# Expert stage of a mixture-of-experts layer: another order for turning the input and for the gated values

## What was changed

TensorE turns the input of tile j + 2 at the end of tile j, ahead of the chunk (3, 1) at place 11, where it turned the input of tile j + 1 at the start of tile j. ScalarE makes the leading part of that input ahead of Silu instead of behind it. VectorE makes the gated values ahead of the lower part of the weight chunk at place 7, where it was place 8; in the last tile it was at place 7 already.

```diff
             def expert(i, s, first, last, more):          # TensorE
                 j = 2 * i + s
-                if not last:
+                if first:
                     for half in range(2):
-                        turn_x(j + 1, 1 - s, i + s, half)
-                if not first:
+                        turn_x(1, 1, 0, half)
+                else:
                     pe.wait_ge(hid_up, j)
                 for p, (c, nxt) in enumerate(LAST_ORDER if last else ORDER):
+                    if (c, nxt) == (3, 1) and more:
+                        for half in range(2):
+                            turn_x(j + 2, s, i + 1, half)
                     if (c, nxt) == (0, 1):
...
             def expert(i, s, first, last, next_order):    # ScalarE
                 j = 2 * i + s
+                if not last:
+                    for half in range(2):
+                        x_hi(j + 1, 1 - s, half)
                 act.wait_ge(chunk_mm, CHUNKS * j + GATE_DONE)
                 if not first:
                     act.wait_ge(hid_up, j)
                 A(sil[:], PS[:, 2, :], ACT.Silu).then_inc(sil_up, 1)
-                if not last:
-                    for half in range(2):
-                        x_hi(j + 1, 1 - s, half)
...
                 for p in range(4, len(order)):            # VectorE
-                    if p == (7 if last else 8):
+                    if p == 7:
                         v.wait_ge(chunk_mm, CHUNKS * j + UP_DONE)
                         v.wait_ge(sil_up, j + 1)
                         if not first:
                             v.wait_ge(hT_mm, j)
                         V.tensor_tensor(hid[:], PS[:, 3, :], sil[:], ALU.mult).then_inc(hid_up, 1)
                     if p == 10:
                         hidden_lo(j)
                     lo_chunk(i, s, p, *order[p])
```

More of the change, by code:

```diff
@@ L1039, in turn_hidden, with expert @@
                 m.then_inc(hT_mm, 1)
-            def expert(i, s, first, last):
+            def expert(i, s, first, last, more):
                 j = 2 * i + s
-                if not last:
+                if first:
                     for half in range(2):
-                        turn_x(j + 1, 1 - s, i + s, half)
-                if not first:
+                        turn_x(1, 1, 0, half)
+                else:
                     pe.wait_ge(hid_up, j)
                 for p, (c, nxt) in enumerate(LAST_ORDER if last else ORDER):
+                    if (c, nxt) == (3, 1) and more:
+                        for half in range(2):
+                            turn_x(j + 2, s, i + 1, half)
                     if (c, nxt) == (0, 1):
@@ L1067, in _ @@
                 products(0, c - AHEAD, c, 0)
-            expert(0, 0, True, False)
-            expert(0, 1, False, False)
-            with pe.Fori(1, TILES // 2) as i:
+            expert(0, 0, True, False, True)
+            expert(0, 1, False, False, True)
+            with pe.Fori(1, TILES // 2 - 1) as i:
                 for s in range(2):
-                    expert(i, s, False, False)
-            expert(TILES // 2, 0, False, True)
+                    expert(i, s, False, False, True)
+            expert(TILES // 2 - 1, 0, False, False, True)
+            expert(TILES // 2 - 1, 1, False, False, False)
+            expert(TILES // 2, 0, False, True, False)
         @block.scalar
```

## What the kernel has to compute

```python
def expert_step(acc, inp):
    wg, wu, wd, cw = inp
    hidden = jax.nn.silu(t @ wg) * (t @ wu)
    return acc + cw[:, None].astype(t.dtype) * (hidden @ wd), None
```

## Where the time went without the edit

| what | value |
|---|---|
| time, median of 3 runs | 1387.32 us (1386.93 to 1389.12) |
| profiled execution, own time | 1387.2 us |
| its span | 1385.4 us |
| PE busy | 1230.6 us (89%) |
| DVE busy | 874.7 us (63%) |
| ACT busy | 695.8 us (50%) |
| POOL busy | 395.5 us (29%) |
| the 31 `hid` instructions start | from 789.3 to 1341.1 us |
| granted TensorE clock, 840 to 1342 us | 1.00 |

### Profiler output for the unedited kernel

The page is one execution under the profiler, slowest core; times in us unless marked ns, Lnnn a source line. Parts: engine busy times, 40 slices in busy tenths (PEclk is TensorE's granted clock), DMA queues, the critical chain, the costliest instruction groups (busy, mean ns, idle before and its releaser), DMA issues.

```text
span 1385.4 us, 17837 instructions
## 1 busy us (share of the span) xinstructions
PE 1230.6 (89%) x6132; PEld 960.8 (69%) x6132; DVE 874.7 (63%) x1199; ACT 695.8 (50%) x965; POOL 395.5 (29%) x361
## 2 busy tenths in 40 slices
PE   2799899799998899999982799999999999999980
PEld 2678788578776677745552577777777788777770
DVE  5498714362544566411116488889988888889972
ACT  5411225433340656511111477777877777777752
POOL 5400100121121830033332143333344444333323
PEclk9879999999998999999996799999999999999995
DMA  9836212121213370021112999898777372626327
GB/s 317 249 122 213 92 32 61 47 74 41 62 46 90 117 274 17 0 94 70 68 61 76 376 370 373 295 350 298 242 242 242 61 242 46 228 59 197 106 37 266
DMA packets 110261, 216.50 MB, mean 156 GB/s; under 512 B 5114, under 2 KB 49242, under 8 KB 110082
## 3 DMA queue, kind: packets, MB, share of 16 engines
q1 hardware_dynamic: 100052, 180.01, 36.8%
q0 software_dynamic: 9488, 33.20, 10.0%
q10 hardware_dynamic: 672, 2.62, 0.5%
HBM read 180.10 MB, written 35.72 MB: 156 GB/s over the span
## 4 chain that ended last, share of the span: by engine, by line
PE 60%; DVE 14%; DMA 10%; issue 8%; ACT 7%; POOL 1%; SPq 0%; DVEq 0%; ACTq 0%; POOLq 0%
PE PS L967 8%; PE PS L725 5%; DVE w_lo L1889 4%; PE PS L1029 4%; PE PS L726 4%; PE PS L1024 4%; PE PS L727 4%; PE PS L1025 4%; PE PS L887 3%; PE PS L1010 3%; PE PS L1008 3%; PE PS L1009 3%; PE PS L862 3%; PE PS L777 3%; DMA wg<-in_expert_w_gate 3%
## 5 line engine op out<-in xcount | busy, mean ns | idle before, releaser
L1008 PE MATMUL PS<-w_hi,XT_hi 128*128 128x512 f32 x496 | 201.1, 405 | 7.3 <-DVE w_lo L1889 5.8
L1010 PE MATMUL PS<-w_hi,XT_lo 128*128 128x512 f32 x496 | 195.6, 394 | 0.0
L1009 PE MATMUL PS<-w_lo,XT_hi 128*128 128x512 f32 x496 | 195.4, 394 | 0.0
L2196 POOL TENSOR_TENSOR w_lo<-wu,w_hi 128x1024 fp32r<-128x1024 f32 x31 | 74.4, 2400 | 361.2 <-ACT w_hi L1389 361.2
L1389 ACT ACTIVATE w_hi<-wu 128x1024 fp32r<-128x1024 f32 x124 | 131.5, 1062 | 49.4 <-PE PS L1029 41.0
L1889 DVE TENSOR_TENSOR w_lo<-wg,w_hi 128x1024 fp32r<-128x1024 f32 x124 | 146.1, 1220 | 11.4 <-ACT w_hi L1389 9.2
L1889 DVE TENSOR_TENSOR w_lo<-wd,w_hi 128x1024 fp32r<-128x1024 f32 x124 | 145.9, 1219 | 2.1 <-ACT w_hi L1389 2.1
L1389 ACT ACTIVATE w_hi<-wg 128x1024 fp32r<-128x1024 f32 x124 | 124.4, 1059 | 24.4 <-DMA wg<-in_expert_w_gate 23.4
L1389 ACT ACTIVATE w_hi<-wd 128x1024 fp32r<-128x1024 f32 x124 | 124.1, 1061 | 1.3
L725 PE MATMUL PS<-hT_hi,w_t_hi 128*128 128x512 f32 x272 | 114.2, 420 | 5.7 <-DVE w_t_lo L1517 5.7
L1889 DVE TENSOR_TENSOR w_lo<-wu,w_hi 128x1024 fp32r<-128x1024 f32 x93 | 111.0, 1221 | 13.0 <-ACT w_hi L1389 9.4
(11 more groups left out here) (318 smaller groups left out, 2367.4 us busy)
## 6 DMA issues: line engine op xcount, KB each, us to landing
wg<-in_expert_w_gate SPq DMA_DIRECT2D x16, 2048.0 KB, 14.7
wu<-in_expert_w_up SPq DMA_DIRECT2D x16, 2048.0 KB, 13.9
wd<-in_expert_w_down SPq DMA_DIRECT2D x16, 2048.0 KB, 14.5
ada<-in_w_ada SPq DMA_DIRECT2D x16, 1024.0 KB, 5.4
w_t<-in_w_in SPq DMA_DIRECT2D x17, 512.0 KB, 4.1
ada_first<-in_w_ada SPq DMA_DIRECT2D x8, 1024.0 KB, 10.0
X<-in_x SPq DMA_DIRECT2D x1, 4096.0 KB, 21.9
acc_rows<-X SPq DMA_DIRECT2D x8, 512.0 KB, 2.6
```

The source lines that it names most:

```text
L1008: mm(o, XT_hi[s][:, k, :], hi, start=(k == 0), stop=False)
L1009: mm(o, XT_hi[s][:, k, :], lo, start=False, stop=False)
L1010: m = mm(o, XT_lo[s][:, k, :], hi, start=False, stop=(k == K - 1))
```

## Measured

Slower: a run takes 0.83% more time than it did.

| kernel | time, median (range) | ratio to before, 95% interval |
|---|---|---|
| before | 1387.12 us (1385.73 to 1389.12) | |
| changed | 1398.98 us (1395.81 to 1399.95) | 1.0083 (1.0064 to 1.0101) |

What follows compares the result with a forecast made beforehand. TensorE was taken to set the pace in the expert stage. A net loss of 0.41 us a tile, about 30 × 0.41 = 12.3 us over the kernel before, gave 1399.5 us, range 1391 to 1404 us.

Steps and rivals of the forecast that it cites:

- The turning of the input and ScalarE's order: TensorE and ScalarE, input turned ahead of chunk (3, 1): same work in another order, paying nothing by itself.
- The reason given: ScalarE: Silu follows a gate product that ends later by the turning, so its first weight chunk starts about when it did.
- The gated values come in time: VectorE at place 7: values start near 1104.05 instead of 1104.78, end by 1104.73; TensorE's 0.30 us wait goes.
- The lower part comes late: Lower part of turned hidden values, behind three VectorE splits: ready 4.69 us after the gated values start, at 1108.74.
- The net per tile: TensorE at the lower part: waits about 0.76 us after arriving 0.30 us sooner; net loss 0.41 us a tile.
- The waits of the kernel before: TensorE before the change: 0.30 us a tile for the hidden values before turning, 0.05 us for the lower part.
- The number of tiles: Loop from up product over VectorE to down product: loss recurs in every tile, about 30 × 0.41 = 12.3 us.
- The other side: VectorE, fed earlier, splits sooner, lower part not late: only the 9.2 us go, 1378 us; chance of faster 0.09.

## Review

### Why the prediction was right

The main cause, as the runs show it: VectorE makes the gated values one weight chunk sooner, and that puts three chunk splits, not two, between them and the lower part of the turned hidden values (`hidT_lo`). TensorE then waits for that part at the first down product of the tile, 21.0 us in 30 waits. What it gets back, the wait for the gated values, is less. From the last matmul ahead of the turning of the gated values to the first one behind the products that need `hidT_lo`, TensorE takes 3.98 us in the kernel before and 4.39 us in the changed one (medians of the tiles): 0.41 us lost a tile. With that one line of VectorE changed alone the kernel before went from 1386.42 to 1397.32 us; with it put back in the changed kernel, and all else left as changed, the time was 1386.37 us; the whole change took 1398.98 us.

Point by point:

- The time. 1399.5 us was predicted, with a range of 1391 to 1404, and 1398.98 was measured.
- The turning of the input and ScalarE's order were said to pay nothing by themselves. With them alone the ratio to before was 0.9994 (0.9983 to 1.0005), so what they bring is under what these runs can tell apart; an undisturbed tile was 0.07 us shorter (18.23 against 18.30 us). The reason given holds too: Silu follows a gate product that ends later by the turning, and ScalarE starts its next weight chunk 4.53 us before the last up matmul of the tile (1105.99 against 1110.52), where in the kernel before it was 4.46 (1117.46 against 1121.92). VectorE got the turned input about 1.4 us sooner (6.23 us before that matmul, 1104.29 against 1110.52, where it was 4.79, 1117.13 against 1121.92) and then sat idle for the next chunk: its wait for `XT_hi` fell from 51.3 to 10.1 us, and its wait for `w_hi` rose from 20.7 to 61.6 us.
- The gated values come in time. They start at 1110.95, 0.43 us after the start of the last up matmul, as computed, and the wait for them fell from 9.2 to 2.0 us.
- The lower part comes late. It was computed to be ready 4.69 us after the start of the gated values, behind three splits. Measured: 1114.96 + 0.68 - 1110.95 = 4.69 us. The Trainium skill, in "PSUM — Partial Sum Buffer", section "Engine vs sequencer instructions", calls VectorE's queue strictly first in, first out. By that rule nothing overtakes the three splits; the trace agrees, since `hidT_lo` had its input at 1113.35 and began at 1114.96, behind them.
- The net per tile. A wait of 0.76 us for the lower part and a net loss of 0.41 us were predicted. The first matmul of L1029 comes 0.83 us after its turn (1114.64 + 0.23 = 1114.87, and it starts at 1115.70), and the undisturbed tile, from one copy of the output rows on VectorE to the next, went from 18.30 us (1114.17 to 1132.47) to 18.72 (1102.74 to 1121.46): 0.42 us.
- The waits of the kernel before were sized too low, at 0.30 and 0.05 us a tile. The 0.30 is the mean of unlike waits: most of the 31 are listed at 0.15 to 0.28 us and three at 1.02, 1.47 and 1.45. By the starts of matmuls the first wait costs 0.31 us and 0.06 more in the matmuls behind it, so that 0.30 was near by luck; with the 0.05 TensorE got 0.42 us back ahead of the new wait and not 0.35. This did not disturb the net loss, since what TensorE saves ahead of `hidT_lo` it waits longer there (0.83 and not 0.76 us): the loss is how much later that part is ready.
- The number of tiles. The loss was said to recur in every tile, 30 x 0.41 = 12.3 us, and 12.1 us were measured on TensorE from the first tile to the last. Here two misses cancel, which is luck. Two early tiles lost nothing: they took 19.59 and 19.58 us in the kernel before and 19.58 and 19.60 in the changed one, with the DMA engines busy throughout (share 1.04). The step from the last tile but one to the last lost 0.82 us (16.09 to 16.91): it has the new wait and nothing is won back, since the kernel before has the gated values at place 7 in the last tile too, and the step into the last turning is 1.17 us in both.
- The other side, 1378 us, needed a lower part that is not late. It was late in 30 tiles, so this did not happen. Made not late by order, with one split fewer ahead of it, the kernel took 1372.31 us.

### What to carry to other kernels

When a helper engine runs a fixed order, moving one product ahead puts what it passes between it and the product that depends on it, so time that stretch against the bottleneck's own way there. Here TensorE gave 3.92 us (1110.95 to its turn at 1114.87); with two splits between, the part took 3.57 us and the kernel gained, with three it took 4.69 us and the kernel lost. Earlier input for an engine that then waits for another one brings nothing; so look which wait comes next on it before counting a gain. And measure what a wait costs from the starts of the bottleneck's instructions in one undisturbed tile, not from the mean of its listed idle times.

### What the runs showed of the hardware

A short wait of TensorE costs more than the idle time listed for it. With both waits gone (the kernel of 1372.31 us, in which `hidT_lo` is made one split sooner) the undisturbed tile took 17.73 us (the first matmul of L1024 at 1099.79 and 1117.52) against 18.30 in the kernel before (1125.75 and 1144.05): 0.57 us less, though the kernel before lists 0.15 us of TensorE's waits in most of these tiles. The difference is visible in the weight loads and in the matmul behind the wait. From the waits and the timeline of the kernel before, which list it for PEld:

```profile
PEld PS L1029 <- DVE hidT_lo L1889: 9.3, 29, 0.4
```

```profile
1105.52 0.66 PE L1038 MATMUL PS<-ident,hid 128*128 128x128 f32 x4 [0.15 <-DVE hid L1935]
...
1106.25 0.40 PE L1009 MATMUL PS<-w_lo,XT_hi 128*128 128x512 f32 x1
...
1108.38 0.30 PEld L1029 LDWEIGHTS PS<-w_hi,hidT_lo 128*128 128x128 f32 x2 [0.32 <-DVE hidT_lo L1889]
...
1108.96 0.40 PE L1024 MATMUL PS<-w_hi,hidT_hi 128*128 128x512 f32 x1
```

From starts of matmuls, the kernel before against that kernel: the step into the turning of the gated values takes 0.54 against 0.23 us, from there to L1009 0.73 against 0.67, the step into L1029 0.28 against 0.23, and from L1029 to the next L1024 0.58 against 0.45. The four differences, 0.31, 0.06, 0.05 and 0.13, make 0.55 of the 0.57 us. In an undisturbed stretch a weight load starts about 0.23 us ahead of its matmul, under the one before; behind the wait at 1108.38 the profile has the load and the matmul of L1029 start together. The Trainium skill, in "TensorE: Matmul & The Clock Gate", section "Step-by-step: what each phase is for", says that the engine pulls weight loads ahead of the matmuls in flight, and that matmuls themselves stay in program order. The trace agrees on both: a load runs under the matmul before it, unless its own operand is late, and no later product fills the wait.

The whole run gained 14.1 us and not 30 x 0.57 = 17.1. From the first L1024 of the first tile to that of the last it took 537.6 us (790.91 to 1328.49) against 549.7, 12.1 us less; the rest lies ahead of it, where the start of this stretch varies from 789.7 to 794.4 us among the five profiled kernels. What is missing lies in the early tiles: the second to the fifth step from one tile's first L1024 to the next one's took 19.04, 19.59, 19.88 and 19.61 us, where the kernel before took 18.36, 18.40, 19.59 and 19.58. In both kernels the DMA engines are busy throughout there (share 1.04, 805 to 883 us), and all of ScalarE's waits for gate and up weights lie before 890 us: 14.7 + 10.4 us, where the kernel before lists 7.6 + 8.4. The trace thus points to the loading of the weights, which TensorE's gain cannot shorten; no run changed that loading, so it is likely and not shown.
